# Scan stage of a hybrid decoder step: low half of y on GpSimd, two buffers for the chunked u, sample sums ahead of the scans, gate matmuls before the last outputs

**Trace summary.** How to read it: one execution, slowest core, us unless ns; L and a number is a source line. 1 busy time by engine, 2 the same in 40 slices (tenths; PEclk the granted TensorE clock), 3 DMA queues, 4 the chain that set the end, 5 groups by cost and what they waited for, 6 DMA issues and landing times.

```text
span 2455.4 us, 41574 instructions
## 1 busy us (share of the span) xinstructions
PE 2373.0 (97%) x16768; PEld 2301.7 (94%) x16768; DVE 1518.7 (62%) x2086; ACT 652.4 (27%) x1359; POOL 1206.3 (49%) x992
## 2 busy tenths in 40 slices
PE   6888989999999999999999999999999999999996
PEld 6777889989999999999989999999999999999995
DVE  7677943267665555566776443477666666556576
ACT  5333421154212122222223101114222222211223
POOL 5500034358554444555448644648655554544440
PEclk8998999999999999999999999999999999999998
DMA  7887941111111111111101211111111111111112
GB/s 302 290 315 251 314 151 49 39 35 52 52 45 51 44 44 44 52 52 44 52 26 42 77 44 44 52 35 36 52 52 52 44 44 51 44 44 44 44 35 77
DMA packets 79126, 197.27 MB, mean 80 GB/s; under 512 B 27376, under 2 KB 35056, under 8 KB 78832
## 3 DMA queue, kind: packets, MB, share of 16 engines
q1 hardware_dynamic: 62544, 154.13, 18.0%
q10 hardware_dynamic: 16416, 40.70, 4.8%
HBM read 175.57 MB, written 19.23 MB: 79 GB/s over the span
## 4 chain that ended last, share of the span: by engine, by line
PE 91%; DVE 4%; DVEq 1%; issue 1%; DMA 1%; POOL 1%; ACT 1%; POOLq 1%; SPq 0%; ACTq 0%
PE bank L724 17%; PE bank L726 17%; PE bank L725 17%; PE bank L1042 8%; PE bank L1044 8%; PE bank L1043 8%; PE bank L1031 2%; PE bank L1033 2%; PE bank L1032 2%; PE bank L706 1%; PE bank L861 1%; PE bank L1206 1%; PE bank L1207 1%; PE bank L862 1%; PE bank L863 1%
## 5 line engine op out<-in xcount | busy, mean ns | idle before, releaser
L724 PE MATMUL bank<-HH,WH 128*128 128x344 f32 x2712 | 868.4, 320 | 0.0
L725 PE MATMUL bank<-HL,WH 128*128 128x344 f32 x2712 | 866.8, 320 | 0.0
L726 PE MATMUL bank<-HH,WL 128*128 128x344 f32 x2712 | 866.8, 320 | 0.0
L495 POOL TENSOR_TENSOR WH<-RAW,ZERO 128x512 fp32r<-128x512 f32 x178 | 224.3, 1260 | 1002.9 <-PE bank L1044 421.8
L2152 DVE SCALAR_TENSOR_TENSOR X<-bank,MOD,X 128x344 f32<-128x344 f32 (+1 forms) x480 | 274.1, 571 | 398.9 <-PE bank L1044 398.9
L726 PEld LDWEIGHTS bank<-HH,WL 128*128 128x128 f32 x2712 | 510.3, 188 | 0.0
L724 PEld LDWEIGHTS bank<-HH,WH 128*128 128x128 f32 x2712 | 510.0, 188 | 0.0
L725 PEld LDWEIGHTS bank<-HL,WH 128*128 128x128 f32 x2712 | 509.9, 188 | 0.0
L1042 PE MATMUL bank<-GH,WH 128*128 128x344 f32 x1248 | 407.1, 326 | 4.4 <-DVE X L2176 4.3
L1044 PE MATMUL bank<-GH,WL 128*128 128x344 f32 x1248 | 399.8, 320 | 0.0
L1043 PE MATMUL bank<-GL,WH 128*128 128x344 f32 x1248 | 399.2, 320 | 0.0
(11 more groups left out here) (359 smaller groups left out, 2847.4 us busy)
## 6 DMA issues: line engine op xcount, KB each, us to landing
RAW<-in_wstream SPq DMA_DIRECT2D x188, 512.0 KB, 3.2
ADA<-in_wada ACTq DMA_DIRECT2D x38, 1024.0 KB, 6.0
s_pack<-PKA SPq DMA_DIRECT2D x7, 832.0 KB, 6.1
PKA<-s_pack SPq DMA_DIRECT2D x10, 512.0 KB, 4.5
XRAW<-in_xT SPq DMA_DIRECT2D x8, 516.0 KB, 15.5
X<-in_xT SPq DMA_DIRECT2D x1, 4128.0 KB, 13.6
ADA<-in_wada SPq DMA_DIRECT2D x4, 1024.0 KB, 8.0
UALL<-in_wada SPq DMA_DIRECT2D x4, 1024.0 KB, 18.0
```

Source lines behind the costliest of these rows:

```text
L495: pool.tensor_tensor(WH[:, slot, cols[0]], RAW[:, slot % 2, cols[0]], bc(ZERO[:, :], [128, 512]), ALU.add)
L724: pe.matmul(o, wh, hh, start=k == 0, stop=False)
L725: pe.matmul(o, wh, hl, start=False, stop=False)
L726: m = pe.matmul(o, wl, hh, start=False, stop=k == KC - 1)
```

**Old kernel.**

- time, median of 3 runs: 2455.74 us (2454.55 to 2457.98)
- profiled execution, its own time: 2457.15 us
- its span in the trace: 2455.4 us
- TensorE matmul busy: 2373.0 us (97%)
- VectorE busy: 1518.7 us (62%)
- ScalarE busy: 652.4 us (27%)
- GpSimd busy: 1206.3 us (49%)
- mean granted TensorE clock: 0.984
- the scan stage: about 216 to 341 us of the span

**Computes.**

```python
u = (h @ w_in).astype(f32).reshape(n, seq, S5_GROUPS, S5_GROUP_CH)      # 64 groups of 16 channels
bu = jnp.einsum('nlgc,gpc->nlgp', u.astype(jnp.complex64), b_bar)
bu = bu.at[:, 0].add(a_bar * h0)
_, states = lax.associative_scan(_lin_combine, (a_seq, bu), axis=1)
y = (jnp.einsum('nlgp,gcp->nlgc', states.real, c_re.astype(f32))
     - jnp.einsum('nlgp,gcp->nlgc', states.imag, c_im.astype(f32)))
y = (y + d_skip.astype(f32).reshape(S5_GROUPS, S5_GROUP_CH) * u).reshape(n, seq, S5_WIDTH)
y = jax.nn.gelu(y).astype(h.dtype)
z = y @ w_glu
out = z[..., :D_MODEL] * jax.nn.sigmoid(z[..., D_MODEL:])
```

**Patch.** GpSimd gets `y_low` for all eight chunks, after its second low unit and before it splits further weights; VectorE has it no more. The chunked `u` goes to `UTS[j % 2]` in place of `UTS[min(j, 1)]`, and ScalarE's write of it waits for the `toeplitz` of two steps before in place of the one before. `sample_y(j - 1)` stands ahead of `scans(j)`. In the last step TensorE does six of the eight k-parts of the first third of the first gate unit before `outputs` (three parts came behind it), and the remaining parts are reordered.

```diff
+            def y_low(j):                                   # GpSimd
+                pool.wait_ge(s_hhy, j + 1)
+                c = S_ORD[j]
+                pool.tensor_tensor(HL[:, c, :], UALL[:, c, :], HH[:, c, :].bitcast(F32), ALU.subtract).then_inc(s_hl, 1)
+
+            for j in range(KC):
+                y_low(j)
-            pool.wait_ge(s_tu, 1)
+            pool.wait_ge(s_tu, KC)
...
-                pe.wait_ge(s_hl, KC - 1)                    # first_glu
+                pe.wait_ge(s_hl, hi)
...
-                                          UTS[min(j, 1)][:, 2 * q + g2, :], start=q == 0, stop=True, skip_group_check=True)
+                                          UTS[j % 2][:, 2 * q + g2, :], start=q == 0, stop=True, skip_group_check=True)
...
-                        m = pe.matmul(BK[2 + g2][:, 128 * q:128 * (q + 1)], UTS[min(j, 1)][:, 2 * q + g2, :], TT[:, 2 * q + g2, :],
+                        m = pe.matmul(BK[2 + g2][:, 128 * q:128 * (q + 1)], UTS[j % 2][:, 2 * q + g2, :], TT[:, 2 * q + g2, :],
...
+                if j == KC - 1:
+                    first_glu(0, 0, KC - 2)
                 outputs(j)
                 if j == KC - 1:
-                    first_glu(0, 0, 3)
+                    first_glu(1, 0, 3)
...
-            first_glu(0, 3, KC - 1)
-            first_glu(1, 0, KC - 1)
-            pe.wait_ge(s_hl, KC)
-            first_glu(0, KC - 1, KC).then_inc(s_up, 1)
-            first_glu(1, KC - 1, KC).then_inc(s_up, 1)
+            first_glu(1, 3, KC - 2)
+            first_glu(0, KC - 2, KC - 1)
+            first_glu(1, KC - 2, KC - 1)
             pe.wait_ge(s_yt, 2 * KC)
-            first_glu(2, 0, KC).then_inc(s_up, 1)
+            first_glu(2, 0, KC - 1)
+            for t in range(3):
+                first_glu(t, KC - 1, KC).then_inc(s_up, 1)
...
-                    act.wait_ge(s_tu, j)                    # take_chunks
+                    act.wait_ge(s_tu, j - 1)
-                    act.activation(UTS[min(j, 1)][:, 4 * h:4 * h + 4, :].rearrange("p g n -> p (g n)"),
+                    act.activation(UTS[j % 2][:, 4 * h:4 * h + 4, :].rearrange("p g n -> p (g n)"),
...
-            def y_low(j):                                   # VectorE
-                dve.wait_ge(s_hhy, j + 1)
-                c = S_ORD[j]
-                tt(HL[:, c, :], UALL[:, c, :], HH[:, c, :].bitcast(F32), S_).then_inc(s_hl, 1)
...
                 chunk_states(j)
-                scans(j)
                 if j:
                     sample_y(j - 1)
+                scans(j)
...
-                if j:
-                    y_low(j - 1)
             sample_y(KC - 1)
-            y_low(KC - 1)
```

**Estimate beforehand.** With VectorE, TensorE and DMA all nearly full in scan steps, a shorter VectorE list alone was expected to gain little. Of the gain at the end 3.5 us stay: 2455.74 - 3.5 = 2452.2 us, range 2448 to 2457.

**After the run.** Run time stayed within half a per cent, up by 0.3%.

| | before | changed |
|---|---|---|
| time, median | 2456.25 us (2454.55 to 2457.98, 8 runs) | 2463.97 us (2461.05 to 2468.45, 8 runs) |
| ratio to before | | 1.003, 95% interval 1.002 to 1.0039 |
| profiled execution, span | 2455.4 us | 2463.3 us |
| first scan to eighth scan | 92.07 us | 97.81 us |
| GpSimd busy | 1206.3 us | 1226.9 us |

The kernel became slower by 0.3%, 7.7 us, and lies above the forecast range of 2448 to 2457 us. First the windows of the changed kernel's profile; the row of before is the earlier trace rows. Columns: window, its length, busy time (and instructions) of PE, PEld, DVE, ACT and POOL, granted clock, DMA share, GB/s.

The account below looks back on a forecast made before the run.

Parts of the forecast that it names:

- GpSimd takes about 2.4 us and isn't free for VectorE.: Scan stage, low half of y: about 2.4 us on GpSimd; VectorE operations with both inputs in SBUF slow beside it.
- In steps with two ada pairs TensorE and DMA set the pace, the GpSimd work falls mostly beside the PSUM reads, and a step shrinks by 0.5 to 1 us.: Scan steps with two ada pairs: GpSimd mostly runs beside chunk_states' PSUM reads; each step perhaps 0.5 to 1 us shorter.
- What was priced for the last two steps alone: Last two scan steps: VectorE gives away 1.23 us and loses up to 2.4, so they get about 1 us longer.
- The last states come 2.5 us sooner.: End of the scan stage: shorter steps and no early wait for HH bring the last states about 2.5 us sooner.
- At the end the first gate unit comes sooner, but x holds part of it back.: After the scans: first gate unit ends 5 to 7 us sooner; x delays the third unit, so 3.5 us stay.
- The way to the other side: Scan stage: GpSimd blocks VectorE 2.4 us in all steps, last states 3 us late, time 2458 us; chance of slower 0.06.

**Why the prediction was wrong.**

Main cause: the low half of y on GpSimd holds VectorE up. In the changed kernel each of the first six subtractions of 2.4 us begins while VectorE is on operations that read two inputs from SBUF, or on a copy from SBUF to SBUF, and the next such operation ends only after it: 12.85 us in all, against 1.23 us saved in each step. The eight steps' scans span 97.81 us where they spanned 92.07. Cutting GpSimd's operation to 8 columns (most of the low half left out) brought 86.97 us and a kernel 0.4% faster than before; keeping it whole but starting it beside VectorE's reads of PSUM brought 86.77 us and a kernel 0.13% faster (ratio 0.9987, interval 0.9979 to 0.9996). With the low half back on VectorE and everything else changed, the time was that of before (0.9995, 0.9986 to 1.0004).

- "GpSimd takes about 2.4 us and isn't free for VectorE." Right: 2.38 us, and up to 2.23 us of standstill. The Trainium skill, SBUF — State Buffer, section "Who interferes with whom", says that VectorE's second pair of SBUF ports is GpSimd's too, that whoever starts first holds it for the whole instruction, and that a VectorE instruction with two SBUF inputs, or in a two-port mode that a copy can enter, then waits. The trace agrees: 0.68 us became 2.87, and a copy of 8 columns 0.17 became 2.19, while four reads of PSUM beside GpSimd stayed at 0.68.
- "In steps with two ada pairs TensorE and DMA set the pace, the GpSimd work falls mostly beside the PSUM reads, and a step shrinks by 0.5 to 1 us." This is the step that failed. (Steps with two ada pairs are those in which TensorE also does two sets of matmuls with other weights, each behind a load of 1 MB.) The pace of 12.5 us was real: the kernel with the 8-column operation has it. But each of the six subtractions began at an operation from SBUF and was over, to within 0.1 us, when VectorE's four PSUM reads began, and the steps averaged 14.0 us (97.81 / 7). HH, for which GpSimd waits, is ready 3.8 to 6.9 us after the scans of a step began, and VectorE's four 128x512 reads of PSUM come only after its rotations, a 128x32 product and a copy, all from SBUF. This does not need VectorE to be late: with the 8-column operation, where nothing held it up, HH was ready 6.8 us after the scans in four of the six steps, and the PSUM reads ran from 7.4 to 9.9 us. That HH comes earlier still, against the scans, once VectorE is held up fits the changed kernel's 3.8 to 6.9 us, but no run separates it. What was priced for the last two steps alone, up to 2.4 us lost against 1.23 saved, came in six of the seven.
- "The last states come 2.5 us sooner." The eighth scan came 5.74 us later, counted from the first.
- "At the end the first gate unit comes sooner, but x holds part of it back." Right in kind. Counted from the eighth scan the first unit was done after 20.03 us where it took 25.40, but the third started after 34.56 us where it took 36.73, so 2.2 us were left of it. TensorE stood 3.04 us for x, and about 13 matmuls then started 0.29 us apart for 0.157, which took back some 1.7 us. The times agree: with the gate matmuls in their old order the third unit started 36.67 us after the eighth scan, without a wait or slow matmuls, and the ratio was the same (1.0029 against 1.003).
- The way to the other side was named, blocking in all steps, with a chance of 0.06 for a kernel slower by over 0.2%, but priced at 2458 us. It took the last states to be 3 us late, where its own figures, 2.4 less 1.23 us in six steps, come to 7 and the runs showed 5.74; and it left out the slow matmuls after the wait for x.

The trace of the kernel before had the place already:

```profile
250.11 2.63 DVE L2029 TENSOR_TENSOR_SCAN TQ<-RHO,TQ 128x128 f32<-128x128 f32 x8
...
256.51 1.07 ACT L1476 ACTIVATE HH<-UALL 128x1032 fp32r<-128x1032 f32 x1
...
257.81 0.19 DVE L1994 TENSOR_TENSOR UM<-PM,UALL 128x32 f32<-128x32 f32 x1
...
258.09 0.17 DVE L2087 COPY SFIN<-GS 128x8 f32<-128x8 f32 x1
```

HH is done at 257.58 us, 7.5 us after the scans began, with the 128x32 product and the copy still to come; in four of the first six steps it is done 7.1 to 7.5 us after them. With the move alone the first three subtractions began at this place, 7.2 to 7.3 us after the scans, and all three stretched that product.

The sum of the profile: 5.74 us in the steps, less 2.17 at the end, and 1.7 for the slow matmuls give 5.3 us. In the two profiled executions the first scan starts 2.23 us apart too, in code that the change doesn't touch; over all kernels of this study it starts between 222.9 and 226.1 us, so this part is taken for scatter. The medians are 7.7 us apart, and the interval of the ratio allows 5 to 10.

The move to GpSimd didn't do it by itself. In the kernel before with that move alone only three of the first six subtractions stretched an operation, the scans spanned 92.48 us, and the time was that of before (1.0003, 0.9991 to 1.0015). With two buffers and early sample sums added, but the gate matmuls in their old order, six did, and the ratio was 1.0029 (1.0019 to 1.0039). How much of the shift each of the two makes stays open.

**What to carry to other kernels.**

Before work goes from VectorE to GpSimd, list which of VectorE's operations have two SBUF inputs, and take the whole GpSimd instruction as a standstill for them, unless a wait pins it beside reads of PSUM: here the pin alone was worth 11 us of the stage. Where the start is left to a third engine, assume the bad meeting in every step, since parts that change nothing on their own can bring it about together: the move alone (1.0003) and the other three parts alone (0.9995) left the time as it was, and all of them cost 0.3%. When a list gets shorter and its engine's busy time doesn't, look at the longest single instances of its operations, not at the sum.

**What the runs showed of the hardware beyond that.**

A copy of only 8 columns from SBUF to SBUF, with one input, was held 2.02 us behind GpSimd. GpSimd is held in its turn: with the gate matmuls in their old order one subtraction began at 268.37 us, during a VectorE product that had begun at 268.25, and took 2.80 us in place of 2.38. And a wait of 3.04 us on TensorE cost more than itself: the matmuls after it started 0.29 us apart for about 3.7 us, with a mean granted clock of 0.72 from 358 to 364 us, before they were back at 0.157. The same followed a wait of 2.90 us in the kernel with GpSimd's start pinned; behind waits of 1.96 us (low half back on VectorE) and 0.86 us (8 columns) the matmuls started 0.157 us apart.
